# Reordering the first tiles, the second weights' loads and the gated transposes of a hybrid decoder layer

**Profiler page.** How to read it: one execution, slowest core, us unless ns; L and a number is a source line. 1 busy time by engine, 2 the same in 40 slices (tenths; PEclk the granted TensorE clock), 3 DMA queues, 4 the chain that set the end, 5 groups by cost and what they waited for, 6 DMA issues and landing times.

```text
span 969.1 us, 20195 instructions; the slowest of 8 cores (963.6 to 969.1 us)
## 1 busy us (share of the span) xinstructions
PE 892.8 (92%) x6000; PEld 478.2 (49%) x6000; DVE 643.6 (66%) x989; ACT 526.8 (54%) x1198; POOL 403.9 (42%) x668
## 2 busy tenths in 40 slices
PE   3978999999999999989889899999999999999996
PEld 2635555556565666644344344444444444444443
DVE  1764777777777777767767138886288872788822
ACT  3434777777777777666565025664065641566510
POOL 4216555555555655575333014444044440344400
PEclk9998999999999999999899899999999999999998
DMA  9995225233223232489949422001220011300012
GB/s 172 171 193 147 95 94 135 92 112 108 101 101 116 103 103 102 121 153 186 192 111 188 104 109 71 7 7 44 87 93 7 6 51 66 114 7 4 6 44 109
DMA packets 33177, 92.89 MB, mean 96 GB/s; under 512 B 3632, under 2 KB 10032, under 8 KB 33072
## 3 DMA queue, kind: packets, MB, share of 16 engines
q1 hardware_dynamic: 25776, 63.81, 19.3%
q0 software_dynamic: 7296, 27.79, 17.9%
HBM read 88.72 MB, written 30.65 MB: 123 GB/s over the span
## 4 chain that ended last, share of the span: by engine, by line
PE 43%; DVE 15%; ACT 14%; issue 12%; DMA 10%; POOL 4%; ACTq 1%; DVEq 0%; POOLq 0%; SPq 0%
PE ps L1148 16%; PE ps L838 10%; PE ps L1173 8%; DVE cc L1813 5%; DVE cc L1816 4%; DMA RA_win<-w_in 4%; PE ps L1006 4%; ACT cc L1481 3%; DMA Wfo<-w_fo 3%; ACT og L1337 2%; DMA Sin<-ss 2%; DMA X<-x 2%; ACT og L1335 2%; ACT ccS L1507 1%; DVE Pc L1552 1%
## 5 line engine op out<-in xcount | busy, mean ns | idle before, releaser
L1173 PE MATMUL ps<-h2T,RA_wfi 128*128 128x512 bf16 x1280 | 290.1, 382 | 13.9 <-DVE cc L1816 11.7
L1173 PEld LDWEIGHTS ps<-h2T,RA_wfi 128*128 128x128 bf16 x1280 | 122.4, 98 | 161.7 <-issue 26.6
L838 PE MATMUL ps<-RA_win,hT 128*128 128x512 bf16 x816 | 192.4, 384 | 7.3 <-DMA RA_win<-w_in 7.3
L1148 PE MATMUL ps<-Wfo,actT 128*128 128x512 bf16 x704 | 155.5, 383 | 4.2 <-DMA Wfo<-w_fo 4.2
L1813 DVE SCALAR_TENSOR_TENSOR cc<-ps,convw,cc 128x511 f32<-128x511 f32 x176 | 131.1, 745 | 34.1 <-ACT carry L1486 31.9
L1481 ACT ACTIVATE cc<-ps,convw 128x512 f32<-128x512 f32 x176 | 133.7, 782 | 25.0 <-PE ps L1173 23.5
L1816 DVE SCALAR_TENSOR_TENSOR cc<-ps,convw,cc 128x510 f32<-128x510 f32 x176 | 131.8, 749 | 18.7 <-DVE cc L1813 0.5
L787 POOL TENSOR_TENSOR actT<-cc,sgl 128x512 bf16<-128x512 f32 x88 | 103.3, 1174 | 72.7 <-DVE cc L1816 62.2
L1452 ACT ACTIVATE sgl<-cc 128x512 bf16<-128x512 f32 x88 | 55.6, 632 | 124.1 <-POOL cc L768 104.5
L838 PEld LDWEIGHTS ps<-RA_win,hT 128*128 128x128 bf16 x816 | 77.3, 99 | 89.6 <-issue 13.5
L1148 PEld LDWEIGHTS ps<-Wfo,actT 128*128 128x128 bf16 x704 | 69.5, 99 | 88.9 <-issue 8.1
(11 more groups left out here) (174 smaller groups left out, 1399.2 us busy)
## 6 DMA issues: line engine op xcount, KB each, us to landing
X<-x SPq DMA_DIRECT2D x18, 512.0 KB, 3.9
x1s<-X SPq DMA_DIRECT2D x17, 512.0 KB, 2.6
X<-x1s SPq DMA_DIRECT2D x17, 512.0 KB, 3.3
y<-X SPq DMA_DIRECT2D x17, 512.0 KB, 2.6
RA_win<-w_in POOLq DMA_DIRECT2D x8, 1024.0 KB, 34.1
Sin<-ss SPq DMA_DIRECT2D x16, 512.0 KB, 3.9
nss<-Sin SPq DMA_DIRECT2D x16, 512.0 KB, 2.7
RA_wfi<-w_fi POOLq DMA_DIRECT2D x8, 1024.0 KB, 19.7
```

Source lines behind the costliest of these rows:

```text
L838: ins = e.matmul(bank(bk), lhsT=hT[i % 3][:, k, :], rhs=Win[:, m, k, :], start=k == 0, stop=k == 7)
L1148: return e.matmul(bank(dbank(ti, hf)), lhsT=lhs, rhs=Wfo[:, c, hf * 512:(hf + 1) * 512], start=c == 0, stop=c == 21)
L1173: ins = e.matmul(bank(f % 4), lhsT=w, rhs=h2T[:, :, k, :], start=k == 0, stop=k == 7)
```

**Starting point.**

| | before |
|---|---|
| time, median of 3 runs | 973.71 us (972.34 to 973.90) |
| profiled execution: time | 970.66 us |
| profiled execution: span of the slowest core (1) | 969.1 us |
| busy PE / DVE / ACT / POOL | 892.8 / 643.6 / 526.8 / 403.9 us |
| TensorE waits, whole span: ACT xn (L809) | 11.9 us in 2 |
| TensorE waits: DVE cc (L1173) | 11.7 us in 19 |
| TensorE waits: ACT ogT (L1006) | 7.5 us in 14 |
| TensorE waits: input weights (L838, L819) | 7.3 us in 4, 4.4 us in 1 |
| TensorE waits: Wfo (L1148), Wfi (L1173) | 4.2 us in 1, 2.1 us in 1 |

**Reference program.**

```python
def _token_mix(h, pos, s_a, s_b, w_in, lb, norm_a, norm_b, w_out):
    proj = h @ w_in                      # 1024 -> 8 x 512
    qa, fa, ia, ga, qb, kb, vb, gb = jnp.split(proj, [...], axis=-1)
    f = lbh + (1.0 - lbh) * sigmoid(fa)
    oa, s_a_new = _hgrn2_chunked(qa, 1.0 - f, jnp.log(f), ia, s_a)
    oa = _rmsnorm(oa, norm_a) * silu(ga)
    ob, s_b_new = _retention_chunked(rope(qb), rope(kb) * DK_B ** -0.5, vb, s_b, log_gamma)
    ob = _groupnorm(ob, norm_b) * silu(gb)
    return jnp.concatenate([oa, ob], axis=-1) @ w_out, s_a_new, s_b_new

x = x + _token_mix(_rmsnorm(x, w_norm1), ...)
up = _rmsnorm(x, w_norm2) @ w_ffn_in     # 1024 -> 2 * 2816
c = conv_b + sum(ext[:, j:j + nt] * conv_w[j] for j in range(3))
u, g = jnp.split(c, 2, axis=-1)
x = x + (silu(g) * u) @ w_ffn_out
y = _rmsnorm(x, w_norm_f)
```

**Change tried.** The prologue's order on TensorE is new: the scores of the first two tiles, the first sample readouts and the first outer products come ahead of the projections on GB. VectorE and ScalarE follow. The two first state loads are issued at VB and GA, ahead of the x tile. In the last mixer step two up-weight loads come earlier. `Wfo` is loaded in six parts instead of five, of which rows 6 to 9 and 15 to 19 are issued at column 9. The gated transposes `Pog(14)` and `Pog(15)` stand between the two parts of a column, and the last `T2` one column later.

```diff
-    WFO = (0, 6, 9, 13, 19)
+    WFO = (0, 6, 9, 13, 15, 19)
 # SyncE
+            e.wait_ge(l_win[VB], 16)
+            load_sin(0)
             e.wait_ge(l_win[GA], 16)
-            load_sin(0)
+            load_sin(1)
             load_x(3)
-            load_sin(1)
 # GpSimd, steps
                     e.wait_ge(t_f, 17)
                     load_wfi(FA)
+                    e.wait_ge(t_rk, 17)
+                    load_wfi(RQ)
+                    load_wfi(RK)
...
-                Ssc(k)
                 if i == 16:
                     e.wait_ge(t_q, 17)
                     load_wfi(QA)
-                    load_wfi(RQ)
-                    load_wfi(RK)
+                Ssc(k)
 # GpSimd, tail
-                elif c == 5:
+                elif c == 6:
                     mvp(16)
+                elif c == 9:
+                    e.wait_ge(d_og, 17)
+                    e.wait_ge(a_on, 17)
+                    load_wfo(1, 6, 9)
+                    load_wfo(4, 15, 19)
...
                     e.dma_start(out=Wfi[:, 16:20]...)
-                    e.wait_ge(d_og, 17)
-                    load_wfo(1, 6, 9)
-                    load_wfo(3, 13, 19)
+                    load_wfo(3, 13, 15)
...
-                elif c == 16:
+                elif c == 17:
                     e.wait_ge(t_xn2, 17)
                     e.wait_ge(o_h2, 16 * 12)
-                    load_wfo(4, 19, 22)
+                    load_wfo(5, 19, 22)
 # TensorE, prologue
             Pqk(1)
+            Psc(0)
             Pga(0)
             Pga(1)
             PkT(1)
             q32T()
-            Pgb(0)
-            Pgb(1)
-            Psc(0)
+            so(0)
             Pva(2)
-            so(0)
             su(0, 1)
             Pvb(2)
-            for i in range(2, 17):
+            Psc(1)
+            so(1)
+            Pu(0)
+            Pgb(0)
+            su(1, 2)
+            Pgb(1)
+            Po(0)
+            PkT(2)
+            Pgb(2)
+            Pga(2)
+            T1(3)
+            Pqk(2)
+            for i in range(3, 17):
 # TensorE, tail and columns
                 if c == 0:
                     Psc(16)
-                    Pog(14)
...
-                elif c == 7:
-                    Pog(15)
...
-                elif c == 15:
+                elif c == 16:
                     T2(16)
...
+                        if s == 0 and part == 1:
+                            if c == 1:
+                                Pog(14)
+                            elif c == 7:
+                                Pog(15)
 # ScalarE: sox(0) ahead of gbx(0); ogTx(14), ogTx(15) behind the first part of columns 1 and 7
-                if c == 0:
-                    ogTx(14)
-                elif c == 2:
+                if c == 2:
...
+                        elif f == 2:
+                            ogTx(14)
+                        elif f == 14:
+                            ogTx(15)
 # VectorE, prologue
-            ropex(2)
-            q32()
-            keys(2)
             mask(0)
             upre(0)
             vb(0)
+            ropex(2)
+            q32()
             upre(1)
             uadd(0)
+            keys(2)
```

More of the change, by code:

```diff
@@ L342, in build_program @@
         l_wfi = [sem("l_wfi%d" % i) for i in range(10)]
-        l_wfo = [sem("l_wfo%d" % i) for i in range(5)]
+        l_wfo = [sem("l_wfo%d" % i) for i in range(6)]
         l_sin, o_sin = [sem("l_sin%d" % i) for i in range(2)], [sem("o_sin%d" % i) for i in range(2)]
@@ L923, in q32T @@
                 e.wait_ge(d_rope, 2)
-                e.wait_ge(a_vb, 2)
+                e.wait_ge(d_scm, 1)
                 for h in range(4):
@@ L934, in Psc @@
                 e.wait_ge(a_qk, i + 1)
-                e.wait_ge(d_q32, 1)
-                if i >= 1:
+                if i == 0:
+                    e.wait_ge(a_vb, 2)
+                else:
+                    e.wait_ge(d_q32, 1)
                     e.wait_ge(d_scm, i)
@@ L1036, in su @@
                 if i == 1:
-                    e.wait_ge(d_scm, 1)
+                    e.wait_ge(d_q32, 1)
                 else:
@@ L1067, in tensor @@
             q32T()
-            Pgb(0)
-            Pgb(1)
-            Psc(0)
+            so(0)
             Pva(2)
-            so(0)
             su(0, 1)
             Pvb(2)
-            for i in range(2, 17):
+            Psc(1)
[11 more added lines that the diff above has]
+            for i in range(3, 17):
                 k, k1 = i - 2, i - 3
-                if i > 2:
-                    Pf(i)
+                Pf(i)
                 Psc(i - 1)
@@ L1081, in tensor @@
                     so(u)
[L1082 to L1087, removed]
+                Prq(i)
+                Pog(k1)
+                Prk(i)
+                Py(k1, 0)
+                Py(k1, 1)
                 Pu(k)
-                if i > 2:
-                    Pq(i)
+                Pq(i)
                 for u in units(i):
@@ L1093, in tensor @@
                 Po(k)
-                if i > 2:
-                    Pva(i)
+                Pva(i)
                 if i + 1 < NT:
                     T1(i + 1)
[L1098 to L1101, removed]
+                Pvb(i)
+                T2(k1)
                 PkT(i)
@@ L1386, in scalar @@
             ktx(1)
+            sox(0)
             gbx(0)
             gbx(1)
-            sox(0)
             for i in range(2, 17):
@@ L1427, in tail @@
                     onx(15, 1)
+                elif c == 5:
                     osq(16)
                 elif c == 7:
-                    ogTx(15)
                     onx(16, 0)
@@ L1774, in tail @@
                     ogx(15)
+                elif c == 6:
                     stats(16)
-                elif c == 6:
                     h2x(14)
```

**Predicted.** TensorE, busy in 92% of the span, was taken as the bound, so only its idle stretches could win time. Terms of 3 + 3.5 + 6 = 12.5 us, about half a microsecond given back, made 961.7 us, range 955 to 968.5.

**Effect.** Run time went down by 0.58%.

The changed kernel takes 967.60 us (median of 4 runs, 966.39 to 969.30) beside 973.54 us before: ratio 0.9942, 95% interval 0.9924 to 0.9961. It is faster by about 5.9 us; 12 us were forecast, with a range of 955 to 968.5 us. A time is the median of all runs of a kernel, while ratios and intervals leave out the slow runs (clearly longer, with a lower granted clock on a die), so that a ratio can differ from that of the medians.

The account below looks back on a forecast made before the run.

Parts of the forecast that it names:

- TensorE is idle in two stretches: Whole kernel: TensorE is busy in 92% of the span; time is won only where it idles and the wait isn't handed on.
- The prologue wins 3 us: First tiles: work not needing the last input weight runs first, state loads earlier; first steady tile at 88.5 not 91.74 us.
- The transposes win 3.5 us: Output projection behind the gated transposes: transposing half a column earlier removes most of its 2.23 us wait and slow products.
- The down products win 6 us: Down products waiting 4.23 us for the last second weights: seven of 22 parts move to a quieter queue, 6 us.
- The sum of 12.5 us: Whole kernel: 3 us prologue, 3.5 us transposes and 6 us down products, about half a microsecond given back.
- the last transposes (2.3 us): The 2.32 us before the last transposes go too, but count nothing because the up weights don't land earlier.
- The way to slower: Seven parts delay the up weights by up to 10 us, early state loads delay gate weights; about 978 us, slower 0.05.

**Why the prediction had the direction right and the size wrong.**

The main cause: two transfers stand one behind the other at the end of the first feed-forward stage (stage 0), the last up weights (needed by column 18) and the last second weights (needed by the down products). The change removed the wait for the second weights and made the down products 3.8 us shorter (42.0 to 38.2 us, median of the cores). It also brought TensorE to column 18 about 8.5 us earlier (516.4 to 507.9 us), but there it waited 7.5 us instead of 2.2 for up weights, so that column 18 started only 2.4 us earlier. On core 1 the 64 products behind the wait then took 2.3 us longer at a lower clock, and over the cores the down products began only 0.3 us earlier (532.8 to 532.5 us). Stage 0 ended 3.8 us earlier in the profiled executions, and their median span fell by 3.7 us (966.6 to 962.9 us); the timed runs, of which they are one each, fell by 5.9 us, from 973.54 to 967.60 us. Splitting the last up-weight load in two, on top of the change, took the wait at column 18 down to 0.6 us and the kernel to 961.31 us, 13.7 us below the 975.05 us of the kernel before in that series; the same split without the change left the kernel at 976.12 beside 975.52 us, for then the second weights still ended the stage.

- *TensorE is idle in two stretches, and time is won only where the wait is not handed on.* Right, and it is the rule that the sum then broke.
- *The prologue wins 3 us.* A little too much, and not where it was forecast: the first steady tile (the first mixer step behind the prologue) starts 0.9 us earlier (92.2 to 91.3 us, median of the cores), but it is then itself shorter, and at the second steady tile the lead is 2.4 us (116.4 to 114.0 us; 1.0 to 2.4 us between the later runs of one series with the old and the new prologue). The state casts came as early as forecast, and on core 1 the second sample readout came 8.2 us earlier. Most of that was lost again behind it: the x tile's transposes were moved behind the gate projections of the third tile, so the steady tile waits 1.21 us for their copy; and those projections wait 4.93 us for values that ScalarE makes only behind the x tile's square and scaling. They then run at the lower clock, as they did before (6.00 and 5.67 us for 16 products).
- *The transposes win 3.5 us.* On core 1 the output projection behind them went from 2.23 us of waiting and 5.30 us to no wait and 3.62 us, so 3.9 us; on four cores, where it had taken 3.4 to 3.6 us before, it is 2.2 to 2.4 us. Part of it was lost at once: the last gated transposes now wait 2.72 us for the residual sum, instead of 0.59 us.
- *The down products win 6 us.* It was 7.0 us on core 1, from whose rows it was sized (45.1 to 38.2 us), but 3.8 us in the median: before, other cores waited only 0.3 to 4.4 us for these weights, and the three cores with the shortest waits here had waited 2.4 to 3.8 us at column 18.
- *The sum of 12.5 us, half a microsecond given back.* This is the step that failed. The prediction saw that the up weights already cost 2.08 us and "don't land earlier", and therefore counted nothing for the last transposes (2.3 us). But the same wait stands behind the prologue and the other transposes too, and their 6.5 us were still added in full. As time saved ahead of column 18 these terms were about right: 3, 3.5 and 2.3 us make 8.8 us, and 8.5 us were measured there, of which 2.5 us were already won where the feed-forward part starts (422.8 to 420.3 us). What they are worth to the kernel is less: at most as much as they issue the load earlier (498.3 to 492.8 us, 5.5 us), and that only if the load doesn't get slower in return. It did get slower, 22.6 instead of 20.5 us from issue to column 18, and TensorE, idle for so long, then took 16.3 instead of 14.0 us for the 64 products behind the wait (core 1).
- *The way to slower: seven parts ahead of the up weights delay them by up to 10 us, and the early state loads delay the gate weights and win nothing.* The first mechanism is real and the size was not: with the new loads alone the time from issue to column 18 was 23.1 us, 2.6 us more than before; with the loads left as they were and only the order of the engines' work changed it was 20.9 us. The Trainium skill ("DMA: Bandwidth & Descriptors", Queues, rings and completion order) says that each DMA engine goes round between the queues that have work for it and, where it tells of the queues of SyncE and ScalarE, that descriptors are consumed in ring order. Longer landing times behind two earlier loads of GpSimd's queue agree with that order. The gate weights did come later, 1.2 us for the first gate projections of core 1 (57.27 to 58.43 us), but the prologue won all the same.

With the old loads put back the changed kernel took 971.07 us beside 975.05 us before (ratio 0.9951, 0.9927 to 0.9975), and with the new loads alone the kernel before took 972.47 us (0.9957, 0.9929 to 0.9985). The changed kernel with one block of VectorE's work moved, measured in the same series, took 967.78 us (0.9913, 0.9890 to 0.9937). So neither the loads nor the order of the work explains the gain alone: by these medians the order is worth 4.0 us where the sum had 6.5, and the loads 2.6 us where it had 6. Left open: how far an earlier issue of the last up weights would go, which was not tried; what share of the 8.5 us at column 18 each moved transpose has; and where some 2 us of the 5.9 us lie, which the two profiled executions don't show (that of the kernel before was 2.9 us faster than its median, that of the changed kernel 1.2 us).

**What to carry to other kernels.**

Behind every wait that a change removes, look for the next transfer on the same path, and credit work ahead of that transfer's landing only by as much as its issue moves up, for all terms of the sum alike. Where one large load holds back the first use of a part of it, two loads with a semaphore each are worth most of the wait (6 us here), but only once no later load ends the stage. Size a term from all cores: the slowest core's rows gave 7.0 us for the down products where the median was 3.8 us.

**What the runs showed of the hardware.**

- The time to land of the same 2 MB load moved with what its queue held: 20.5 us from issue to first use before and 20.9 us with only the order of the work changed, but 22.6 us after the change, with two loads of 0.75 and 1 MB issued some 17 us ahead of it (22.5 to 24.3 us in three more runs with these loads). On core 1 the transfer engines were busy all through the last 9 us of it (share 1.01).
- A wait of 9.14 us cost more than its length: the granted clock was 0.53 in the 5 us behind it and the 64 products took 2.3 us longer, while behind 2.08 us it stayed at 1.00. The length alone doesn't decide: behind waits of 2.2 to 2.5 us at one and the same place, four cores ran 16 products in 5.2 to 5.3 us and four in 3.4 to 3.6 us.
- The wait for the second weights differed between the cores of one execution of one program, 0.3 to 4.4 us, and so did the start of the first steady tile, 90.7 to 94.4 us.
